# Decay by matmul, and values and exponentials moved ahead in the attention pipelines of a three-layer kernel

## The chip, the cores and the metric

The kernel runs on one core of a Trainium2 chip. A core has five engines that work side by side, each through its own queue in strict program order: TensorE (PE in the profile), VectorE (DVE), ScalarE (ACT), GpSimd (POOL) and SyncE (SP), which here only issues DMAs. They wait for each other through semaphores. The metric is the device time of one execution in microseconds (us).

## The reference

Three transformer layers run over 256 tokens of width 1024, in float32. The parts that matter here are three attentions, of which two are causal over all 256 tokens and one is a sliding window:

```python
# first layer ("M1"): forgetting attention, 6 heads, beside 4 heads of cross attention
s = einsum('bhtd,bhsd->bhts', qb, kb) * scale
s = s + c[:, :, start:end, None] - c[:, :, None, :end]     # c = cumsum(log_f), the decay
s = where(mask, s, NEG_INF)
p = softmax(s); out = einsum('bhts,bhsd->bthd', p, vb)
# second layer ("MA"): sliding window attention, 16 heads, a bias by distance, a sink per head
# third layer ("MB"): latent attention, 16 heads, rotary part, causal
```

The term `c[start:end]` is the same for all keys of a row, so the softmax does not see it; the kernel only needs minus `c` at the keys, called `nct` below (scaled by 8, since the scores are scaled by 1/8 later). Around each attention stand projections and feed-forward blocks, which are plain products.

## The kernel before, in words

All weights stream through SBUF in blocks. Each block is split into a high and a low float32r part (lines 218 and 225), and a product is three matmuls (lines 244 to 246). The stages follow each other: M1, F0, F1, MA, F2, F3, MB, F4, where F is a feed-forward stage.

An attention works on pairs of heads: 5 pairs in M1 (pairs 0 and 1 are cross attention, 2 to 4 are the forgetting heads, "fox"), 8 in MA and 8 in MB. It is a software pipeline over steps n = 0, 1, 2, ..., written out by hand for each engine:

- PE, `attention_tensor` (507): scores of pair n into banks 0 and 1 (474), what stands `between` (other transposes of the stage), the transposes of pair n-2's weights into banks 2 and 3 (487, here called the turn), and the products with the values of pair n-3 (499, here called the values).
- DVE, `attention_vector` (585): for pair n, one instruction for each 128 rows adds the mask and takes the maximum (564, here the max); it copies the scores to the pair's buffer of weights. Then the low part of the output of pair n-4 (582), and the scaling of pair n-1's weights by the reciprocal of their sum (574, 576).
- ACT, `attention_scalar` (541): copies the turned weights of pair n-2 from PSUM to SBUF (535, here the copies), takes the exponentials of pair n (523, in MA also one for the sink, 526), and copies out the output of pair n-3 (539).

The waits that tie these together:

- The scores of pair n+1 wait until the max of pair n is done (`negmax_ready`, 467), as both use banks 0 and 1.
- The buffer of weights is one of four, by head, so the max of a head of pair n waits until the same head of pair n-2 is turned (`turned_psum`, 559).
- The exponentials of a head wait for its max (521).
- The copies of a head wait for its turn (531), and until the values of the same head of the pair before are done (`o_psum`, 533), as `prob_t` has one place for each of two heads.
- The turn of pair m and the values of pair m-1 wait for both copies of pair m-1 (`turned_ready`, 481 and 493).

For the fox heads, the decay is added as part of the mask. ACT writes `nct` (6 rows by 256, line 1285); POOL stores it to DRAM (1099), loads it back to all 128 partitions (1101), and cuts it causally in two instructions (1104, 1106), after which `decay_ready` lets DVE take the max of the first fox head (653).

Of the kernel before, what the change touches and what calls it, by code (L numbers as in the profile page):

```python
# [14 lines left out]
TT = 2  # L15
# [15 lines left out]
def build(nc, i, out):  # L31
# [72 lines left out]
    with ExitStack() as ctx:  # L104
# [340 lines left out]
        class Head:  # L445
# [3 lines left out]

            def __init__(self, e, q, k, v, mask, minus_scale, tile, row, prob, causal=True, sink=None, minus_sink=None,  # L450
                         wait_tensor=None, wait_vector=None):
                self.e, self.q, self.k, self.v, self.mask, self.minus_scale = e, q, k, v, mask, minus_scale
                self.prob = prob[e % 4]
                self.tile, self.row, self.causal, self.sink = tile, row, causal, sink
                self.wait_tensor, self.wait_vector, self.minus_sink = wait_tensor, wait_vector, minus_sink
# [8 lines left out]
        def scores_tensor(pair):  # L464
            e = pair[0].e
            if e >= 2:
                nc.tensor.wait_ge(negmax_ready, e)
            for h in pair:
                if h.wait_tensor:
                    h.wait_tensor()  # L470
            for t in range(TT):
                n = pair[0].keys(t)
                for h in pair:
                    last = nc.tensor.matmul(ps[:, h.e % 2, t * TOK:t * TOK + n], h.q(t), h.k(n), start=True, stop=True, skip_group_check=True)  # L474
                    if t == TT - 1:
                        last.then_inc(scores_psum, 1)

        def turn_tensor(pair):
# [28 lines left out]
        def attention_tensor(heads, between=None):  # L507
            pairs = pairs_of(heads)
            for n in range(len(pairs) + 3):
                if n < len(pairs):  # L510
                    scores_tensor(pairs[n])
                if between:
                    between(n)
                if 2 <= n < len(pairs) + 2:
                    turn_tensor(pairs[n - 2])
                if n >= 3:
                    values_tensor(pairs[n - 3])

# [22 lines left out]
        def attention_scalar(heads, between=None):  # L541
            pairs = pairs_of(heads)
            for n in range(len(pairs) + 3):
                if between:
                    between(n)
                if 2 <= n < len(pairs) + 2:
                    for h in pairs[n - 2]:
                        turned_scalar(h)
                if n < len(pairs):
                    for h in pairs[n]:  # L550
                        exp_scalar(h)
                if n >= 3:
                    out_scalar(pairs[n - 3][1])

        def max_vector(h):
# [54 lines left out]
        ws_t = carve(6156, G, P)  # L610
        first_decay = carve(6924, H1, P)
        decay = act[:, :, :].rearrange("p a b -> p (a b)").rearrange("p (h c) -> p h c", h=H1)
        decays = nc.dram_tensor("decays", (H1, TOK), F32, kind="Internal").ap()
        decay_stored = sem("decay_stored")
        decay_landed = sem("decay_landed")
        decay_ready = sem("decay_ready")
        nct = arena[0:6, 7692:7948]
# [31 lines left out]
        def head_fox(h):  # L649
            r = (h % 2) * HD  # L650
            return Head(HM + h, lambda t: fqk[r:r + HD, h // 2, t * P:(t + 1) * P], lambda n: fqk[r:r + HD, 3 + h // 2, 0:n],
                        lambda s: fv[:, s, h * HD:(h + 1) * HD], lambda t: decay[:, h, :] if t else first_decay[:, h, :],
                        lambda t: -0.125, 3 + h // 2, r, prob_whole, wait_vector=(lambda: nc.vector.wait_ge(decay_ready, 1)) if h == 0 else None)

# [405 lines left out]
        def _(pool):  # L1060
# [26 lines left out]
            dist_pool(0)  # L1087
            dist_pool(1)
            pool.wait_ge(small_landed, 32)

            nc.gpsimd.affine_select(out=ws, in_=ws, compare_op=ALU.is_ge, fill=0.0,
                                    base=0, pattern=[[0, G], [-1, P]], channel_multiplier=1).then_inc(ws_ready, 1)
            for c in range(2, CHUNKS):
                dist_pool(c)
            pool.wait_ge(v_sumsq, 1)
            rsqrt_pool(rsv, ssv, HD, v_rstd)

            pool.wait_ge(nct_ready, 1)
            nc.gpsimd.dma_start(decays, nct).then_inc(decay_stored, 16)
            pool.wait_ge(decay_stored, 16)  # L1100
            nc.gpsimd.dma_start(decay.rearrange("p h c -> p (h c)"),
                                decays.rearrange("h c -> (h c)").unsqueeze(0).to_broadcast([P, H1 * TOK])).then_inc(decay_landed, 16)
            pool.wait_ge(decay_landed, 16)
            nc.gpsimd.affine_select(out=first_decay, in_=decay[:, :, 0:P], compare_op=ALU.is_ge, fill=NEG,
                                    base=0, pattern=[[0, H1], [-1, P]], channel_multiplier=1)
            nc.gpsimd.affine_select(out=decay[:, :, P:TOK], in_=decay[:, :, P:TOK], compare_op=ALU.is_ge, fill=NEG,
                                    base=0, pattern=[[0, H1], [-1, P]], channel_multiplier=1).then_inc(decay_ready, 1)
            add_normed_pool(0)
# [573 lines left out]
        def _(tensor):  # L1682
# [39 lines left out]
            def gated_turn(n):  # L1722
                if n == 0:
                    tensor.wait_ge(v_ready, 1)
                    tensor.wait_ge(ws_t_ready, 3)
                    for t in range(TT):
                        for g in range(G):
                            last = nc.tensor.matmul(ps[:, 6 + t, g * HD:(g + 1) * HD], ws_t[:, g, :], uv[:, t, 384 + g * HD:384 + (g + 1) * HD],
                                                    start=True, stop=True, skip_group_check=True)
                    last.then_inc(mixed_psum, 1)  # L1730
                    tensor.wait_ge(bias_out, CHUNKS)
                if n == 2:
                    tensor.wait_ge(oa_ready, 1)
# [132 lines left out]
```

## Time and profile before

| | |
|---|---|
| median of 3 runs | 1350.01 us (1349.95 to 1352.49) |
| the profiled execution's own time | 1349.95 us |
| its span, first to last instruction | 1348.2 us |
| PE busy | 1261.8 us, 94% of the span |
| DVE, ACT, POOL busy | 746.8, 607.7, 116.9 us |
| mean granted clock of TensorE | 0.977 of full speed |
| M1 attention, first scores to projection | 100.8 to 132.3 us |
| MA attention | 583.8 to 625.7 us |
| MB attention | 1084.0 to 1127.1 us |

The three attentions together take some 117 of the 1348 us. The rest is mostly long rows of products on PE. PE counts as busy while its matmuls are in the array, and the ends are modelled, so a group of matmuls in a timeline row reaches some 0.07 us into the one behind it.

### The profile page before, as it was taken

The page shows a single profiled execution, that of the slowest core. Times are in us where ns is not written, and L with a number is a line of the kernel's source. Part 1 is how long each engine was busy: PE and PEld are TensorE (multiplying, and loading weights), DVE is VectorE, ACT ScalarE, POOL GpSimd, SP SyncE. Part 2 cuts the span into 40 slices and gives each one's busy share as a digit, 9 for nine tenths or more (in the row PEclk, how much of TensorE's full clock was granted, in tenths as well). Part 3 has the DMA queues.
Part 4 walks back from the last instruction along what each step waited for, and adds up shares of the span by engine and source line. Part 5 has one row for each costly group of instructions (what it writes and reads, how often), then busy time and mean ns, then how long its engine had stood idle before and what let it go on. Part 6 is the DMA issues. An engine that isn't in the chain of part 4 may idle for free.

```text
span 1348.2 us, 21252 instructions
## 1 busy us (share of the span) xinstructions
PE 1261.8 (94%) x8850; PEld 1166.2 (86%) x8850; DVE 746.8 (55%) x932; ACT 607.7 (45%) x790; POOL 116.9 (9%) x165
## 2 busy tenths in 40 slices
PE   6997899999899999978999999999999778999998
PEld 6895899999799999856999999899998667999997
DVE  4786365555555555574555554655554674555553
ACT  6455444444443333565433334433334584433332
POOL 4441100000300000140000000100000330000000
PEclk9898999999899999988999999999999989999999
DMA  9962165556455555450455555555553312455530
GB/s 314 331 187 93 63 200 187 190 189 202 142 190 188 187 187 188 140 166 24 138 188 187 187 187 187 155 186 184 186 177 122 125 45 94 144 188 187 187 125 32
DMA packets 167267, 221.65 MB, mean 164 GB/s; under 512 B 6057, under 2 KB 148461, under 8 KB 167069
## 3 DMA queue, kind: packets, MB, share of 16 engines
q1 hardware_dynamic: 164572, 212.28, 48.9%
q0 software_dynamic: 2624, 8.37, 1.9%
q8 instruction: 51, 0.84, 0.3%
q14 instruction: 20, 0.16, 0.0%
HBM read 213.26 MB, written 7.38 MB: 164 GB/s over the span
## 4 chain that ended last, share of the span: by engine, by line
PE 66%; DVE 4%; ACT 2%; issue 1%; POOL 1%; POOLq 0%; DVEq 0%
PE ps L244 21%; PE ps L245 21%; PE ps L246 21%; PE ps L474 1%; DVE arena L564 1%; PE ps L344 1%; PE ps L487 1%; DVE x L387 1%; PE ps L499 1%; DVE arena L576 0%; DVE h_lo L365 0%; ACT h_hi L357 0%; DVE act L564 0%; ACT w_hi L218 0%; DVE w_lo L236 0%
## 5 line engine op out<-in xcount | busy, mean ns | idle before, releaser
L225 DVE TENSOR_TENSOR w_lo<-raw,w_hi 128x2048 fp32r<-128x2048 f32 x194 | 442.4, 2284 | 292.7 <-ACT w_hi L218 292.6
L218 ACT CAST w_hi<-raw 128x2048 fp32r<-128x2048 f32 x197 | 372.6, 1892 | 342.6 <-PE ps L246 331.0
L244 PE MATMUL ps<-h_hi,w_hi 128*128 128x256 f32 x1744 | 494.6, 284 | 4.8 <-DVE h_lo L365 4.8
L245 PE MATMUL ps<-h_lo,w_hi 128*128 128x256 f32 x1744 | 493.4, 283 | 0.0
L246 PE MATMUL ps<-h_hi,w_lo 128*128 128x256 f32 x1744 | 493.4, 283 | 0.0
L244 PEld LDWEIGHTS ps<-h_hi,w_hi 128*128 128x128 f32 x1744 | 334.4, 192 | 8.1 <-issue 3.2
L245 PEld LDWEIGHTS ps<-h_lo,w_hi 128*128 128x128 f32 x1744 | 334.5, 192 | 2.1
L246 PEld LDWEIGHTS ps<-h_hi,w_lo 128*128 128x128 f32 x1744 | 334.4, 192 | 0.0
L244 PE MATMUL ps<-w_hi,act_hi 128*128 128x512 f32 x480 | 187.6, 391 | 1.3 <-DVE act_lo L934 1.3
L245 PE MATMUL ps<-w_lo,act_hi 128*128 128x512 f32 x480 | 187.4, 390 | 0.0
L246 PE MATMUL ps<-w_hi,act_lo 128*128 128x512 f32 x480 | 186.7, 389 | 0.0
L244 PE MATMUL ps<-w_hi,h_hi 128*128 128x256 f32 (+3 forms) x420 | 124.6, 297 | 7.1 <-DVE h_lo L365 3.6
L245 PE MATMUL ps<-w_lo,h_hi 128*128 128x256 f32 (+3 forms) x420 | 123.1, 293 | 0.0
L246 PE MATMUL ps<-w_hi,h_lo 128*128 128x256 f32 (+3 forms) x420 | 122.8, 292 | 0.0
L244 PEld LDWEIGHTS ps<-w_hi,act_hi 128*128 128x128 f32 x480 | 90.3, 188 | 19.1 <-DVE act_lo L934 1.8
L246 PEld LDWEIGHTS ps<-w_hi,act_lo 128*128 128x128 f32 x480 | 90.1, 188 | 19.1
L245 PEld LDWEIGHTS ps<-w_lo,act_hi 128*128 128x128 f32 x480 | 90.3, 188 | 16.6
L1025 ACT ACTIVATE arena<-ps 128x512 f32<-128x512 f32 x44 | 26.3, 597 | 171.0 <-PE ps L246 171.0
L244 PEld LDWEIGHTS ps<-w_hi,h_hi 128*128 128x128 f32 x420 | 82.6, 197 | 9.9 <-issue 4.8
L309 POOL TENSOR_SCALAR rstd<-sums 128x1 f32<-128x1 f32 (+1 forms) x24 | 8.2, 343 | 928.7 <-ACT scratch L303 685.3
L245 PEld LDWEIGHTS ps<-w_lo,h_hi 128*128 128x128 f32 x420 | 82.7, 197 | 1.1
L246 PEld LDWEIGHTS ps<-w_hi,h_lo 128*128 128x128 f32 x420 | 82.6, 197 | 1.0
(222 smaller groups left out, 958.1 us busy)
## 6 DMA issues: line engine op xcount, KB each, us to landing
raw<-in_ffn_wg SPq DMA_DIRECT2D x44, 1024.0 KB, 5.3
raw<-in_ffn_wu SPq DMA_DIRECT2D x44, 1024.0 KB, 5.3
raw<-in_ffn_wd SPq DMA_DIRECT2D x44, 1024.0 KB, 4.9
raw<-in_w_ff SPq DMA_DIRECT2D x32, 1024.0 KB, 5.3
raw<-in_w_in SPq DMA_DIRECT2D x8, 1024.0 KB, 15.6
raw<-in_a_w_in SPq DMA_DIRECT2D x5, 1024.0 KB, 5.3
canvas<-act POOLq DMA_DIRECT2D x6, 688.0 KB, 12.0
raw<-in_w_out SPq DMA_DIRECT2D x4, 1024.0 KB, 6.7
```

The lines of the kernel that those rows point to most:

```text
L218: nc.scalar.copy(w_hi[:, b % RING, 0:n], raw[:, b % RAW, 0:n]).then_inc(hi_ready, 1)
L225: nc.vector.tensor_tensor(w_lo[:, b % RING, 0:n], raw[:, b % RAW, 0:n], w_hi[:, b % RING, 0:n].bitcast(F32), ALU.subtract).then_inc(lo_rea ...
L244: nc.tensor.matmul(to, still[0], moving[0], start=start, stop=False, skip_group_check=True)
L245: nc.tensor.matmul(to, still[0], moving[1], start=False, stop=False, skip_group_check=True)
L246: return nc.tensor.matmul(to, still[1], moving[0], start=False, stop=stop, skip_group_check=True)
L344: last = nc.tensor.matmul(ps[:, k // 2, col:col + P], source[:, t, k * P:(k + 1) * P], diag[:, t, :], start=True, stop=True, skip_group_ch ...
L387: nc.vector.scalar_tensor_tensor(x[:, t, :], ps[:, 4 + 2 * t:6 + 2 * t, :].rearrange("p b c -> p (b c)"), scale, x[:, t, :], ALU.mult, ALU ...
L474: last = nc.tensor.matmul(ps[:, h.e % 2, t * TOK:t * TOK + n], h.q(t), h.k(n), start=True, stop=True, skip_group_check=True)
L487: last = nc.tensor.transpose(ps[:, 2 + h.e % 2, col:col + P], h.weights(t)[:, s * P:(s + 1) * P], ident[:, :])
L499: last = nc.tensor.matmul(ps[h.row:h.row + HD, 4 + n % 2, q0:TOK], h.v(s), prob_t[:, h.e % 2, s * TOK:(s + 1) * TOK - q0], start=s == 0, s ...
L564: last = nc.vector.tensor_tensor_reduce(h.weights(t), ps[:, e % 2, t * TOK:t * TOK + n], h.mask(t), h.minus_scale(t), 3.0e38 if h.sink is ...
L1025: nc.scalar.activation(tanh_g[:, s % 2, :], ps[:, s % 2, :], ACT.Tanh, scale=0.5).then_inc(tanh_ready[st], 1)
```

## The change

Two things are changed. First, the decay of the fox heads: instead of a mask that is broadcast through DRAM, a second matmul is accumulated onto the scores. Its stationary operand is `sel`, a 6 x 128 slice that is 1 in the row of the head and 0 elsewhere, and its moving operand is `nct`. DVE then uses the constant causal mask. POOL builds `sel` early in M1, and no longer does the store, the load and the two cuts. Second, in all three attentions, PE does the values of pair n-3 ahead of the turn of pair n-2, and ACT does the exponentials of pair n and the output of pair n-3 ahead of the copies of pair n-2.

```diff
             for t in range(TT):
                 n = pair[0].keys(t)
                 for h in pair:
-                    last = nc.tensor.matmul(ps[:, h.e % 2, t * TOK:t * TOK + n], h.q(t), h.k(n), start=True, stop=True, skip_group_check=True)
-                    if t == TT - 1:
+                    last = nc.tensor.matmul(ps[:, h.e % 2, t * TOK:t * TOK + n], h.q(t), h.k(n), start=True, stop=h.extra is None,
+                                            skip_group_check=True)
+                    if t == TT - 1 and not h.extra:
                         last.then_inc(scores_psum, 1)
+                for h in pair:
+                    if h.extra:
+                        last = nc.tensor.matmul(ps[:, h.e % 2, t * TOK:t * TOK + n], h.extra[0], h.extra[1](n), start=False, stop=True,
+                                                skip_group_check=True)
+                        if t == TT - 1:
+                            last.then_inc(scores_psum, 1)
...
                 if between:
                     between(n)
+                if n >= 3:
+                    values_tensor(pairs[n - 3])
                 if 2 <= n < len(pairs) + 2:
                     turn_tensor(pairs[n - 2])
-                if n >= 3:
-                    values_tensor(pairs[n - 3])
...
-                if 2 <= n < len(pairs) + 2:
-                    for h in pairs[n - 2]:
-                        turned_scalar(h)
                 if n < len(pairs):
                     for h in pairs[n]:
                         exp_scalar(h)
                 if n >= 3:
                     out_scalar(pairs[n - 3][1])
+                if 2 <= n < len(pairs) + 2:
+                    for h in pairs[n - 2]:
+                        turned_scalar(h)
...
-        first_decay = carve(6924, H1, P)
-        decay = act[:, :, :].rearrange("p a b -> p (a b)").rearrange("p (h c) -> p h c", h=H1)
...
+        sel = arena[0:6, 6924:7692].rearrange("p (h c) -> p h c", h=H1)
...
-                        lambda s: fv[:, s, h * HD:(h + 1) * HD], lambda t: decay[:, h, :] if t else first_decay[:, h, :],
-                        lambda t: -0.125, 3 + h // 2, r, prob_whole, wait_vector=(lambda: nc.vector.wait_ge(decay_ready, 1)) if h == 0 else None)
+                        lambda s: fv[:, s, h * HD:(h + 1) * HD], lambda t: causal[:, 2 * P - t * P:3 * P],
+                        lambda t: -0.125, 3 + h // 2, r, prob_whole, extra=(sel[:, h, :], lambda n: nct[:, 0:n]))
...
+            pool_then(nc.gpsimd.memset(sel[:, :, :], 1.0))
+            nc.gpsimd.affine_select(out=sel[:, :, :], in_=sel[:, :, :], compare_op=ALU.is_equal, fill=0.0,
+                                    base=0, pattern=[[-1, H1], [0, P]], channel_multiplier=1).then_inc(tables_ready, 1)
             pool.wait_ge(small_landed, 32)
...
-            pool.wait_ge(nct_ready, 1)
-            nc.gpsimd.dma_start(decays, nct).then_inc(decay_stored, 16)
...
+                    tensor.wait_ge(nct_ready, 1)
                     tensor.wait_ge(bias_out, CHUNKS)
+                    tensor.wait_ge(tables_ready, 2)
```

On PE in M1, from the scores of pair 3 to the values of pair 1, the queue before reads as follows (L474 scores, L487 turn, L499 values):

```order
L474 MATMUL ps<-arena 128x128 x2
L474 MATMUL ps<-arena 128x256 x2
L487 MATMUL ps<-ident,scratch 128x128 x8
L499 MATMUL ps<-arena 64x256 x4
L474 MATMUL ps<-arena 128x128 x2
L474 MATMUL ps<-arena 128x256 x2
L487 MATMUL ps<-ident,scratch 128x128 x6
L499 MATMUL ps<-arena 64x256 x4
```

The same stretch of PE's queue now (L480 is the added matmul, L494 the turn, L506 the values):

```order
L474 MATMUL ps<-arena 128x128 x2
L480 MATMUL ps<-arena 128x128 x2
L474 MATMUL ps<-arena 128x256 x2
L480 MATMUL ps<-arena 128x256 x2
L506 MATMUL ps<-arena 64x256 x4
L494 MATMUL ps<-ident,scratch 128x128 x8
L474 MATMUL ps<-arena 128x128 x2
L480 MATMUL ps<-arena 128x128 x2
L474 MATMUL ps<-arena 128x256 x2
L480 MATMUL ps<-arena 128x256 x2
L506 MATMUL ps<-arena 64x256 x4
L494 MATMUL ps<-ident,scratch 128x128 x6
```

The values have moved from behind the turn to ahead of it, and each pair of fox heads has four more matmuls behind its four.

On ACT in MA, the step n = 3 before (L535 the copies of pair 1, L523 and L526 the exponentials of pair 3, L539 the output of pair 0):

```order
L535 COPY arena<-ps 128x384 x2
L523 ACTIVATE arena,small<-arena,small 128x128
L523 ACTIVATE arena,small<-arena,small 128x256
L526 ACTIVATE small<-small,keep 128x2
L523 ACTIVATE arena,small<-arena,small 128x128
L523 ACTIVATE arena,small<-arena,small 128x256
L526 ACTIVATE small<-small,keep 128x2
L539 CAST h_hi<-ps 128x256
```

The same step now (L530 and L533 the exponentials, L546 the output, L542 the copies):

```order
L530 ACTIVATE arena,small<-arena,small 128x128
L530 ACTIVATE arena,small<-arena,small 128x256
L533 ACTIVATE small<-small,keep 128x2
L530 ACTIVATE arena,small<-arena,small 128x128
L530 ACTIVATE arena,small<-arena,small 128x256
L533 ACTIVATE small<-small,keep 128x2
L546 CAST h_hi<-ps 128x256
L542 COPY arena<-ps 128x384 x2
```

The two copies have moved from the head of the step to its end, behind seven other instructions of ACT.

## Rows read from the trace of the kernel before

**Rows 1.** The page, part 4: the chain that ended last, by engine.

```profile
PE 66%; DVE 4%; ACT 2%; issue 1%; POOL 1%; POOLq 0%; DVEq 0%
```

**Rows 2.** Waits, whole run: engine, line, whom for, us in all, times, longest.

```profile
ACT arena L535 <- PE ps L499: 14.1, 13, 2.9
...
PE ps L474 <- DVE small L564: 12.7, 14, 4.0
```

**Rows 3.** Timeline of PE in MA: start, us, engine, line, op, tiles, count [idle before].

```profile
590.62 1.65 PE L474 MATMUL ps<-arena 64*128 64x128 f32 x8 [4.00 <-DVE small L564]
...
595.43 0.90 PE L487 MATMUL ps<-ident,act 128*128 128x128 f32 x3
...
609.33 0.52 PE L487 MATMUL ps<-ident,act 128*128 128x128 f32 x3 [0.35 <-DVE act L576]
...
610.57 0.87 PE L499 MATMUL ps<-arena 128*64 128x256 f32 x8
611.60 0.93 PE L474 MATMUL ps<-arena 64*128 64x128 f32 x8 [0.15 <-DVE small L564]
...
616.42 0.52 PE L487 MATMUL ps<-ident,act 128*128 128x128 f32 x3 [1.43 <-DVE act L576]
...
624.14 1.55 PE L499 MATMUL ps<-arena 128*64 128x256 f32 x8 [1.00 <-ACT arena L535]
```

**Rows 4.** Timeline of ACT in MA.

```profile
608.73 0.41 ACT L523 ACTIVATE arena<-arena,small 128x128 f32<-128x128 f32 x1
...
610.87 0.35 ACT L539 CAST h_hi<-ps 128x256 fp32r<-128x256 f32 x1
611.53 0.86 ACT L535 COPY arena<-ps 128x384 f32<-128x384 f32 x2 [0.31 <-PE ps L499]
```

**Rows 5.** Timeline of DVE in MA.

```profile
609.98 0.35 DVE L564 CUSTOM_DVE_ANT_0 act<-ps,arena,small 128x128 f32<-128x128 f32 x1
...
610.66 0.09 DVE L564 DVE_READ_ACCUMULATOR2_ANT small<- 128x1 f32 x1
```

**Rows 6.** Timeline of PE and ACT in MB.

```profile
1095.61 0.49 PE L487 MATMUL ps<-ident,act 128*128 128x128 f32 x3
...
1106.90 0.41 ACT L523 ACTIVATE act<-act,small 128x128 f32<-128x128 f32 x1
...
1108.66 0.36 ACT L539 CAST h_hi<-ps 128x256 fp32r<-128x256 f32 x1
...
1120.70 0.52 PE L487 MATMUL ps<-ident,act 128*128 128x128 f32 x3 [2.25 <-DVE act L576]
...
1126.29 0.87 PE L499 MATMUL ps<-arena 128*64 128x256 f32 x8 [1.00 <-ACT arena L535]
```

**Rows 7.** Timeline of PE in M1.

```profile
114.68 1.70 PE L487 MATMUL ps<-ident,scratch 128*128 128x128 f32 x8
...
121.45 0.93 PE L474 MATMUL ps<-arena 64*128 64x128 f32 x8 [1.09 <-DVE small L564]
...
125.34 1.12 PE L487 MATMUL ps<-ident,scratch 128*128 128x128 f32 x6 [1.01 <-ACT arena L535]
126.38 0.87 PE L499 MATMUL ps<-arena 128*64 128x256 f32 x8
...
132.26 0.39 PE L244 MATMUL ps<-w_hi,h_hi 128*128 128x256 f32 x1
```

**Rows 8.** Timeline of POOL and DVE in M1: the decay's way.

```profile
103.82 0.62 POOL L1099 DMA_DIRECT2D decays<-arena  x1 [1.93 <-ACT arena L1285]
...
113.99 0.86 POOL L1106 TENSOR_SCALAR_AFFINE_SELECT act<-act 128x768 f32<-128x768 f32 x1
...
115.87 0.29 DVE L564 CUSTOM_DVE_ANT_0 scratch<-ps,arena 128x128 f32<-128x128 f32 x1 [2.71 <-PE ps L487]
```

**Rows 9.** Windows of PE: stretch, us, busy (instructions), granted clock, DMA share, GB/s.

```profile
588.00:592.00 4.00, 1.38 (x8) 0.50 0.40 110
...
1120.00:1124.00 4.00, 2.25 (x17) 1.00 0.60 244
```

More of the change, by code:

```diff
@@ L445, in build, with __init__ @@
         class Head:
-            def __init__(self, e, q, k, v, mask, minus_scale, tile, row, prob, causal=True, sink=None, minus_sink=None,
+            def __init__(self, e, q, k, v, mask, minus_scale, tile, row, prob, causal=True, extra=None, sink=None, minus_sink=None,
                          wait_tensor=None, wait_vector=None):
@@ L453, in __init__ @@
                 self.prob = prob[e % 4]
-                self.tile, self.row, self.causal, self.sink = tile, row, causal, sink
+                self.tile, self.row, self.causal, self.extra, self.sink = tile, row, causal, extra, sink
                 self.wait_tensor, self.wait_vector, self.minus_sink = wait_tensor, wait_vector, minus_sink
@@ L610, in build @@
         ws_t = carve(6156, G, P)
-        first_decay = carve(6924, H1, P)
-        decay = act[:, :, :].rearrange("p a b -> p (a b)").rearrange("p (h c) -> p h c", h=H1)
[L613 to L616, printed above, removed]
+        sel = arena[0:6, 6924:7692].rearrange("p (h c) -> p h c", h=H1)
         nct = arena[0:6, 7692:7948]
@@ L1096, in _ @@
             rsqrt_pool(rsv, ssv, HD, v_rstd)
-            pool.wait_ge(nct_ready, 1)
-            nc.gpsimd.dma_start(decays, nct).then_inc(decay_stored, 16)
[L1100 to L1107, printed above, removed]
             add_normed_pool(0)
```

## The prediction, written before the changed kernel was run

> **What bounds the kernel now.** I read the page first, then the waits, then the timeline of each engine through the three attentions. By the page's chain, PE holds 66% of the path that sets the end and no other engine over 4% [rows 1]; most of that is products, which the change does not touch. So only the stretches count in which PE waits for the pipelines of the attentions. The waits name two there: ACT's copies wait 14.1 us in 13 waits for the values, and PE's scores 12.7 us for the max (a further part of that wait is booked on the weight loads) [rows 2]. Both waits stand on the pieces that the change reorders.
>
> The timelines show how fast each pipeline turns over. I measure it from the turn of pair 0 to the turn of the pair whose turn first has no exponentials left beside it. In MA that is from 595.43 to 616.42, 20.99 us for six rounds, 3.5 us each [rows 3]. In MB it is 1095.61 to 1120.70, 25.09 us for six, 4.2 each [rows 6]. In M1 it is 114.68 to 125.34, 10.66 us for three [rows 7]. Behind that comes the drain: two more values, one more turn, and in all it takes 6.9 us in M1 (125.34 to 132.26) [rows 7], 6.4 in MB (1120.70 to 1126.29, and 0.8 for the last values) [rows 6] and 9.3 in MA (616.42 to 624.14 and 1.55) [rows 3]. MA's drain is longer only because its matmuls run at half clock: the same eight records take 1.55 us there and 0.87 in the rounds [rows 3].
>
> **The decay.** Store, load and cuts run from 103.82 to 114.85 (113.99 and 0.86). The first fox max starts at 115.87, and what released it is PE's turn, 1.0 us behind the decay [rows 8]. The turn is still there in the new order, so removing the round trip gives nothing. Its cover is that 1.0 us: it would have counted only if the turn had come earlier.
>
> What is added is four matmuls for each of three fox pairs. The trace has no matmul of this shape (6 rows onto 128 columns of the array, 128 and 256 moved). The nearest row is the scores of the same pair, with the same columns on both sides: 0.93 us [rows 7]. From below it is 0 (hidden under a wait for ACT), from above twice that, at half clock, 1.9 us. For pair 2 it stands ahead of the turn of pair 0, and that on the path: 0.9 us, which I take. For pairs 3 and 4 PE waits for ACT's copies anyway in the new order (below), and I take nothing; without that cover it would be 1.9 us more. The new masks are read by the same DVE instruction. `sel` takes POOL some 1.6 us early in M1, at worst a delay of as much in a chain that does not end at the attention; I take 0. `nct` is ready before POOL's store at 103.82 [rows 8], and the new wait for it stands behind the mixing matmuls; what is queued behind it on PE, the scores of pair 1, comes later than that, so 0.
>
> **The order.** Now follow one turn. Before, PE turned pair n-2 right after the scores, and did the values of pair n-3 behind it, while DVE took the max of pair n. ACT made the copies first and the exponentials behind them. So the copies of one round and the exponentials ran beside what the turn had released, and neither waited for the other.
>
> After the change, a ring closes over all engines. The turn of pair n-2 frees the buffer for the max of pair n. The exponentials of pair n wait for that max. The copies of pair n-2 stand behind these exponentials, although their turn has long been done. The values of pair n-2 wait for the copies, and now stand ahead of the turn of pair n-1, which has all that it needs. The round is therefore the sum of its parts, for MA:
>
> - from the end of the first head's turn to its max 0.13 us (609.33 and 0.52, then 609.98), and the max itself 0.77 (609.98 to 610.66 and 0.09) [rows 3, 5];
> - the handover to ACT, some 0.05, and the exponentials of both heads with the sinks 2.14 (608.73 to 610.87) [rows 4];
> - the output, 0.35 long but 0.3 until the next can start, and the copies 0.86 [rows 4];
> - the handover to PE 0.07, the values 0.80 (0.87 less the overlap), and the first head's turn 0.5 [rows 3].
>
> That is 5.62 us. Six rounds make 33.7 in place of 20.99: +12.7 us.
>
> In MB there are no sinks, and the exponentials take 1.76 (1106.90 to 1108.66) [rows 6]. The other parts are the same, so the round is 5.24 and six make 31.4 in place of 25.09: +6.3. The transposes of the next queries and keys and their copies are on neither side of the ring: PE does them while ACT takes the exponentials, and ACT's four copies of 1.4 us in all end before the next max. M1 has the same round without sinks, 5.24, and 0.3 once for the wider heads of the cross attention: 3 x 5.24 + 0.3 = 16.0 in place of 10.66, so +5.4, and 0.9 for the added matmul.
>
> Not all is loss. In the drain no exponentials are left, and the new order is the better one: the copy of the first head runs beside the turn of the second, where before both waited for the values behind it. From a turn to the next it is 0.75 (the turn) + 0.5 (the copy of the second head and the wait for it) + 0.15 + 0.80 (values) = 2.2 where the trace has 3.2. Two of these make 4.4 in place of 6.9 in M1 and 6.4 in MB: -2.5 and -2.0. For MA at half clock, with 1.5 for a turn and for the values, it is 7.2 in place of 9.3: -2.1.
>
> The sum at the clocks of before: M1 +0.9 +5.4 -2.5 = 3.8; MA 12.7 -2.1 = 10.6; MB 6.3 -2.0 = 4.3. Together +18.7 us.
>
> **The clock.** The last round of each attention has no scores in it. PE then waits from the end of the turn until the copies: a round less turn and values, 5.24 - 1.55 = 3.7 us in M1 and MB, and 4.1 in MA. A gap of 4.00 us stands in the trace ahead of the scores at 590.62, and the granted clock around it is 0.50, the lower of the two levels (1.2 in place of 2.4 GHz) [rows 3, 9]. A gap of 2.25 us at 1120.70 left it at 1.00 [rows 6, 9]. The new gap is nearer to the first. Where the clock falls, values, drain and the first products run at half: the drain takes 7.2 in place of 4.4, and the values and turn before it 1.1 more, some 3.9 if it lasted through. I take 2.3 for each of M1 and MB, since PE is busy again and the clock should come back on the way, and nothing in MA, whose drain was at half already. Bounds: 0 and 3.9 each. With it the sum is +23.3 us.
>
> The profiled execution took 1349.95 us, its span 1348.2 and 1.75 around it. It is within 0.1 us of the median of the runs, so the forecast for that is the same number: 1349.95 + 23.3 = 1373.3, say 1373 us.
>
> **The rivals.**
>
> A, the clock does not fall in M1 and MB: the gap of 3.7 us is short of 4.00, and there is no row between 2.25 and it. Then +18.7, 1369 us.
>
> B, in MA the clock is low through the rounds. PE works there only 0.93 + 0.87 + 1.0 = 2.8 of 5.6 us, less than now, with gaps of about 1.3 and 1.7 us in each round. For: the clock was 0.50 in a stretch with 1.38 of 4 us busy [rows 9]. Against: 2.25 of 4 us at full clock in MB, and that is 56% beside 50% here. In a round, the values would take 0.7 and the first turn 0.3 more, so +1.0 for each of six rounds, and +6 on the forecast: 1379 us. The Trainium skill ("TensorE: Matmul & The Clock Gate", section "HAM oscillation — how this bites in real kernels") tells of a kernel whose PE waits between groups of matmuls and throttles anew in every pass. By that rule this rival would hold; the trace so far agrees only for the 4.00 us gap.
>
> C, the orders cost next to nothing: the ring is there only if the max really waits for the turn and the copies can't pass the exponentials. If one half of it were slack, say the max's buffer were free early, the copies would come in time, PE's order alone would shift work that is as long one way as the other, and only the 0.9 us of the added matmul and a few tenths for each round would stay: 1352 us. Against it stands the wait at 115.87, which shows a max released by a turn [rows 8], and the same in each round of MB.
>
> D, faster. The gain of the drain holds and the rounds lose nothing: ACT's 14.1 us of waits for the values [rows 2] would be the bound, and the exponentials would fill them. Then M1, MA and MB give 2.5 + 2.1 + 2.0 = 6.6 less 0.9, so 1344 us. It decides from the point where the exponentials end before the turn of their own step. But they can't start before it, by the buffer, so this holds only where the buffer does not bind.
>
> **How the numbers follow.** The forecast has 0.52, A 0.22, B 0.16, C 0.05, D 0.05. The forecast's own range, by the bounds of the clock, the hidden matmuls and 0.2 us of error in each of fifteen rounds, is 1367 to 1379. A and B lie about within it. The range that should hold 8 of 10 is 1360 to 1384; it leaves out C and D, and 0.1 for ring parts that overlap more than I count. What differs by under 0.2%, 2.7 us, a measurement of this kernel can't tell from no change. C at 1352 lies within that, with half of its chance taken as slower. So slower 0.93, same 0.03, faster 0.04.
>
> **What would show it.** Right: in the changed trace, the turns of MA lie 5.6 us apart, those of MB and M1's fox pairs 5.2. ACT's copies are released by nothing (they come right behind the output), and the waits of PE's values for ACT's copies grow to some 1.5 us each in MA. The span from the last values to the first products is what it was. The wait of 14.1 us for the values is gone from the copies. Half clock stands in the windows behind the last exponentials of M1 and MB; if it is 1.00 there, A. If it is 0.5 in the middle of MA, B. Wrong: the distances between the turns are those of before, or the copies run before the exponentials have ended; a long wait of the max for the scores of a fox pair would mean that the added matmuls are not hidden.

## The result and the profile after

The changed kernel takes 1387.6 us (median of four runs, 1386.47 to 1389.51), against 1351.1 for the kernel before beside it: a ratio of 1.027, 95% interval 1.025 to 1.029. It is slower, as forecast, but by 36 us where 23 were forecast, and outside the range. The profiled execution took 1387.43 us, 37.5 more than that of before.

All of it lies in the three attentions. From the first scores of each to the first product behind it, in the profiled executions:

| | before | changed | difference | forecast |
|---|---|---|---|---|
| M1 | 31.4 us | 46.4 us | +15.0 | 3.8 and 2.3 for the clock |
| MA | 41.9 | 57.9 | +16.1 | 10.6 |
| MB | 43.1 | 49.3 | +6.3 | 4.3 and 2.3 |

The three differences sum to 37.4 us. The waits of the changed kernel, in the form of [rows 2] (engine, line, whom for, us in all, times, longest; L542 is the copies, L506 the values, L474 the scores, L571 the max):

```profile
PEld ps L506 <- ACT arena L542: 27.3, 18, 4.0
...
PE ps L506 <- ACT arena L542: 20.5, 15, 3.6
PE ps L474 <- DVE small L571: 19.9, 14, 4.0
```

ACT's 14.1 us of waits for the values are gone, as they had to be. In their place PE's values now wait for ACT's copies, 20.5 us, and the scores wait longer for the max, 19.9 against 12.7.

Two rounds of MA in the changed kernel, PE's timeline (L494 is the turn):

```profile
632.47 0.93 PE L474 MATMUL ps<-arena 64*128 64x128 f32 x8 [0.99 <-DVE small L571]
635.06 1.55 PE L506 MATMUL ps<-arena 128*64 128x256 f32 x8 [1.67 <-ACT arena L542]
636.54 0.90 PE L494 MATMUL ps<-ident,act 128*128 128x128 f32 x3
637.24 0.85 PE L494 MATMUL ps<-ident,arena 128*128 128x128 f32 x3
639.07 0.93 PE L474 MATMUL ps<-arena 64*128 64x128 f32 x8 [0.99 <-DVE small L571]
641.66 1.54 PE L506 MATMUL ps<-arena 128*64 128x256 f32 x8 [1.67 <-ACT arena L542]
643.13 1.54 PE L494 MATMUL ps<-ident,arena 128*128 128x128 f32 x6
648.25 1.31 PE L506 MATMUL ps<-arena 128*64 128x256 f32 x8 [3.58 <-ACT arena L542]
```

The scores wait for the max, the values for the copies, and the turn comes right behind the values: the ring of the forecast. But the round is 6.60 us (632.47 to 639.07), not 5.6: values and turn take 1.55 us each where [rows 3] has 0.87 for the values in a round, half clock. The scores of the same two rounds take 0.93 us, which is full clock, so from here on the clock changed between its two levels within a round; from 608 to 628 us it was at 0.50 throughout. Over the whole attention of MA the granted clock was 0.64.

ACT in one of these rounds:

```profile
638.38 0.40 ACT L530 ACTIVATE act<-act,small 128x128 f32<-128x128 f32 x1 [3.37 <-DVE small L571]
...
640.77 0.84 ACT L542 COPY arena<-ps 128x384 f32<-128x384 f32 x2
```

It waited 3.37 us for the max before it could take an exponential. By the end of that wait the turned weights of the pair lay ready to be copied, those of the first head for 1 us (its turn starts at 636.54 and takes 0.90), but ACT copied them only at 640.77, behind the exponentials. That is the cost of the new order in ACT's queue.

M1 looks different. Its PE (L480 is the added matmul):

```profile
118.88 0.80 PE L474 MATMUL ps<-arena 64*128 64x128 f32 x4 [0.85 <-DVE small L571]
119.61 1.22 PE L480 MATMUL ps<-arena 6*128 6x128 f32 x4
120.75 1.23 PE L474 MATMUL ps<-arena 64*128 64x256 f32 x4
121.91 2.07 PE L480 MATMUL ps<-arena 6*128 6x256 f32 x4
123.91 1.97 PE L506 MATMUL ps<-arena 128*64 128x256 f32 x8
125.81 1.97 PE L494 MATMUL ps<-ident,scratch 128*128 128x128 f32 x8
128.63 0.80 PE L474 MATMUL ps<-arena 64*128 64x128 f32 x4 [0.84 <-DVE small L571]
```

The round is 9.75 us (118.88 to 128.63), and PE waits in it for 0.84 us only. The values of these two rounds do not wait for ACT at all. So here it is not the ring through ACT that sets the round but PE itself, with the added matmuls at 3.3 us for a pair of heads (1.22 and 2.07), where its scores, of the same columns, take 2.0 (0.80 and 1.23). And PE is at half clock from 112 to 136 us, although it is busy for nearly all of it.

### The profile page after: what moved, and what is told of

The parts are those of the page before. It is cut to its first block, busy times and chain, and to the rows that moved or that the text cites. A ratio compares the mean times of both kernels' runs of the same rounds, so it can differ in the third digit from the quotient of the medians.

```text
span 1385.4 us, 21297 instructions
## 1 busy us (share of the span) xinstructions
PE 1286.3 (93%) x8874; PEld 1181.4 (85%) x8874; DVE 748.0 (54%) x932; ACT 608.6 (44%) x790; POOL 115.1 (8%) x163
## 4 chain that ended last, share of the span: by engine, by line
PE 65%; ACT 3%; DVE 3%; issue 1%; POOL 1%; POOLq 0%; DVEq 0%; ACTq 0%
PE ps L244 20%; PE ps L245 20%; PE ps L246 20%; PE ps L506 1%; PE ps L474 1%; PE ps L494 1%; ACT arena L530 1%; PE ps L344 1%; ACT arena L542 1%; DVE x L387 1%; DVE arena L571 0%; DVE h_lo L365 0%; ACT h_hi L357 0%; DVE act L571 0%; ACT w_hi L218 0%
## 5 line engine op out<-in xcount | busy, mean ns | idle before, releaser
L245 PEld LDWEIGHTS ps<-w_lo,act_hi 128*128 128x128 f32 x480 | 90.3, 188 | 16.6
```

Source lines behind the costliest of these rows:

```text
L245: nc.tensor.matmul(to, still[0], moving[1], start=False, stop=False, skip_group_check=True)
```

## The experiments

Four parts had to be told apart: the decay, PE's order, ACT's order, and the clock. Lengths of attentions are those of the profiled executions, measured as in the table above. MB has a length that varies with no part of the change: from its first scores to its first turn it takes 11.6 us in some profiled executions and 15.5 in others (the clock comes back sooner or later there; e5 and e11 lie at 11.5 and 13.4), so for MB the rounds are compared, or what follows the first turn. M1 varies too, but less: from its first scores to its first turn it takes 13.5 to 15.0 us in the six profiled executions without the added matmuls (before, e2, e3, e4, e5, e10).

### e1, only the decay by matmul

```diff
 # the changed kernel, with both orders as before
-                if n >= 3:
-                    values_tensor(pairs[n - 3])
                 if 2 <= n < len(pairs) + 2:
                     turn_tensor(pairs[n - 2])
+                if n >= 3:
+                    values_tensor(pairs[n - 3])
 # and on ACT the copies ahead of exponentials and output
```

> The decay by added matmuls, both orders as before. In the changed kernel the four added matmuls of a fox pair take 3.3 us at half clock, where I had priced them at 0.93. My theory: the excess of M1 over the forecast (15 us lost where 6 were expected) is these matmuls, priced too low, because the two heads of a pair both use the same six rows and so do not run side by side as the scores of a pair do; that price stands ahead of every turn of a fox pair. Then M1's attention grows here by 3 to 10 us (1.3 us for a pair at full clock, 3.2 at half), MA and MB stay at 35.1 and 43.1 us, and the time is 1355 us (1353 to 1361). Rival: the excess is the orders and the low clock they bring; then the added matmuls cost about 1 us here and the time is 1351.

Measured: 1367.9 us, ratio 1.012 (1.0075 to 1.016). M1 takes 43.2 us, 11.7 more than before; MA 43.2. The decay alone costs more than the upper end that I had given it, and most of the excess in M1; 3.9 us of the rest is MB's way to its first turn, 15.5 us here. Windows of PE through it (stretch, us, busy, granted clock, DMA share, GB/s):

```profile
112.00:116.00 4.00, 3.24 (x13) 0.50 0.00 0
116.00:120.00 4.00, 4.00 (x15) 0.50 0.00 0
120.00:124.00 4.00, 3.15 (x15) 0.50 0.02 4
124.00:128.00 4.00, 4.00 (x13) 0.50 0.00 0
128.00:132.00 4.00, 4.00 (x25) 0.70 0.00 0
```

PE is busy 14.4 of 16 us and the clock stays at its lower level. In the timeline of e1 the added matmuls of one pair take 1.22 and 2.07 us at half clock, those of the last pair, at full clock, 0.71 and 1.13.

### e2, only the two orders

```diff
 # the kernel before, with the two hunks of the change in attention_tensor and attention_scalar
```

> Both new orders, the decay through DRAM as before. My theory: MA's attention takes 51 us and MB's 49 as in the changed kernel (16 and 6 us more than before), and M1's grows only by the ring, 4 to 6 us, in place of 15: time 1377 us (1374 to 1380). Rival (the orders and the low clock explain M1 as well): M1 grows by 13 to 15 here too and the time is 1385 to 1387.

Measured: 1383.3 us (1377.5 to 1387.0), ratio 1.024 (1.020 to 1.029); the profiled execution took 1377.5. M1 takes 37.0 us, 5.5 more than before, MA 56.2, and MB's rounds are 5.37 us. So the prediction's sum for M1 comes near without the decay: +2.9 of rounds less drain and 2.3 of clock had been forecast, 5.2. In its parts the rounds are longer than forecast, 5.63 to 5.75 us and not 5.24. The median is above what I expected of the sum, and the four runs spread over 9 us, as do the thirteen of the kernel before that stand beside them (1346.7 to 1356.6); the lengths are what tells the theories apart.

Orders and decay do not quite add up in M1: 5.5 and 11.7 make 17.2, and both together cost 15.0. But 1.4 us of that difference stands ahead of the first turn, where the orders can't act: that stretch takes 17.4 us in e1 and 15.7 in the changed kernel, with the same instructions. Behind the first turn it is 5.9 and 8.2 against 13.2 together. The 0.9 us left would fit that PE's values no longer wait for ACT beside the added matmuls, so that part of the one loss lies inside the other; it is too small to show it.

### e3 and e4, one order each

```diff
 # e3, on the kernel before: PE alone
+                if n >= 3:
+                    values_tensor(pairs[n - 3])
                 if 2 <= n < len(pairs) + 2:
                     turn_tensor(pairs[n - 2])
-                if n >= 3:
-                    values_tensor(pairs[n - 3])
 # e4, on the kernel before: ACT alone, the copies behind exponentials and output
```

> Only PE's values ahead of its turn; ACT's copies stand ahead of the exponentials as before. My theory: the loss needs the copies behind the exponentials, since that puts the exponentials into the ring. Here a round is longer by the values of 0.8 us only where PE's turn was what DVE waited for (MB), and in the drain a little is won. MB +1 to +2 us, MA -1 to +1, M1 about 0: time 1351 us (1349 to 1355). Rival (PE's order alone carries the loss, since it delays each turn): half of the loss or more, over 1362 us.

> Only ACT's copies behind exponentials and output; PE turns first and takes the values behind, as before. My theory: the copies come late just as in the changed kernel, only the 0.8 us of values are not ahead of the turn. By the parts of the ring: MA 5.0 to 5.5 us for a round at half clock, M1 4.6, MB 4.5. Sum +10 to +17, time 1363 us (1358 to 1368). Rival (the loss comes with PE's order): 1350 to 1353.

Measured: e3 1351.5 us, ratio 0.999 (0.997 to 1.001); e4 1371.1 us, ratio 1.016 (1.011 to 1.022), above the 1368 to which its range went. In the whole time PE's order by itself costs nothing, and ACT's carries the larger part of the loss. Stage by stage it is not that simple:

| round, us | before | e3 (PE) | e4 (ACT) | e2 (both) |
|---|---|---|---|---|
| MA | 3.5 | 3.8 | 4.8 to 5.1 | 6.6 |
| MB, first four | 4.42 | 5.37 | 4.42 | 5.37 |
| MB, last two | 3.55, 3.87 | 4.50, 3.42 | 4.36, 4.41 | 5.22, 5.89 |
| MB, from the first turn on | 31.5 | 34.0 | 35.7 | 37.7 |

In MA the two orders reinforce each other, as the ring says (about 1 us of the 6.6 is the clock, see e8). In the first four rounds of MB, ACT's order does nothing, and PE's alone gives the whole of the longer round. Here is why, from PE's timeline in MB of the changed kernel:

```profile
1134.05 1.58 PE L474 MATMUL ps<-arena 96*128 96x128 f32 x8 [1.32 <-DVE small L571]
...
1136.43 0.87 PE L506 MATMUL ps<-arena 128*64 128x256 f32 x8
1137.23 0.55 PE L494 MATMUL ps<-ident,act 128*128 128x128 f32 x3
1137.62 0.49 PE L494 MATMUL ps<-ident,arena 128*128 128x128 f32 x3
1139.42 1.58 PE L474 MATMUL ps<-arena 96*128 96x128 f32 x8 [1.32 <-DVE small L571]
...
1152.38 0.87 PE L506 MATMUL ps<-arena 128*64 128x256 f32 x8 [0.64 <-ACT arena L542]
1153.18 0.88 PE L494 MATMUL ps<-ident,arena 128*128 128x128 f32 x6
1157.59 1.55 PE L506 MATMUL ps<-arena 128*64 128x256 f32 x8 [3.54 <-ACT arena L542]
```

The values at 1136.43 wait for nothing. PE goes without a break from the scores through the transposes of the next pair's queries and keys (left out at the dots) and the values to the turn, then DVE's max, then the next scores: the ring is PE's own queue and the max, and the copies are in time. The values ahead of the turn put 0.8 us into it. My ring through ACT came out at 5.24 us beside it, nearly the same number from the wrong chain.

In the last two rounds no queries and keys are left to transpose, and the ring through ACT is there: the values at 1152.38 and 1157.59 wait for its copies. The fifth round takes 5.2 us, as that ring was summed, and the sixth 5.9 with the values at half clock. These two are half of what MB's rounds lose (3.7 of 7.4 us). In them and in the drain ACT's order costs 4.2 us by itself (e4). PE's order, with what the drain gives back, costs 2.5 (e3).

That e3 still comes out even is the drain: 4.6 us in M1, 5.0 in MA and 4.6 in MB, where before has 6.9, 9.2 and 6.4.

### e6 and e7, what the added matmuls cost and what they do to the clock

```diff
 # e6, on e1: sel and nct a second time, on rows 64 to 69, for the odd heads
+        sel2 = arena[64:70, 6924:7692].rearrange("p (h c) -> p h c", h=H1)
+        nct2 = arena[64:70, 7692:7948]
...
+            nc.scalar.activation(nct2, ps[0:6, 4, 0:256], ACT.Copy, scale=-8.0).then_inc(nct_ready, 1)
 # e7, on e1: both on all 128 rows, zeros from row 6 on
-        sel = arena[0:6, 6924:7692].rearrange("p (h c) -> p h c", h=H1)
+        sel = carve(6924, H1, P)
+        nct_all = arena[:, 7692:7948]
```

> The decay by matmul with the orders of before, as in e1, but sel and nct stand twice, on rows 0 to 5 for even heads and 64 to 69 for odd ones, so that the two added matmuls of a pair use different rows of the array, as its scores do. Theory (the rows are shared, so the two heads' matmuls run one behind the other): four scores records of a pair take 0.80 and 1.23 us at half clock, the four added ones 1.22 and 2.07; on separate rows they take what the scores take, so 1.2 us less for a pair at half clock, M1's attention comes down from 43.2 to about 39 us if the clock stays low and to 35 if it rises, time 1356 to 1362 us. Rival (the price is that of a six-row matmul as such): the added matmuls keep their 1.22 and 2.07 us and the time stays at 1366.

> As e1, but sel and nct are taken on all 128 rows, with zeros from row 6 on. In e1 the granted clock stayed at 0.50 from 108 to 128 us, with PE busy 17.3 of 20 us; with the decay through DRAM it was back at 1.00 from 116. Theory (matmuls on six rows do not bring the clock back): on 128 rows it is at 1.00 from 116 to 120 us on, the added matmuls take 0.6 and 1.1 us, and M1's attention 35 to 38 us, time 1356 to 1360. Rival (it is how the work is spread, or that the operands are mostly zeros, and the rows have no part in it): clock and time as in e1, 1366 us.

Measured: e6 1358.3 us, ratio 1.008 (1.005 to 1.012), M1 39.5 us; e7 1355.8 us, ratio 1.004 (1.002 to 1.006), M1 34.6 us. Both theories hold. First e6, two added groups and the scores between them, at half clock:

```profile
112.48 0.80 PE L480 MATMUL ps<-arena 6*128 6x128 f32 x4
113.21 1.23 PE L474 MATMUL ps<-arena 64*128 64x256 f32 x4
114.36 1.22 PE L480 MATMUL ps<-arena 6*128 6x256 f32 x4
```

On separate rows the added matmuls take 0.80 and 1.22 us, what the scores of the same columns take (0.80 and 1.23), and in e1 on the same rows 1.22 and 2.07. So, by these times, the two heads of a pair run side by side in the array when they use different rows, and one behind the other when they share them. The scores of M1 always had their two heads on rows 0 to 63 and 64 to 127.

Then e7. Its matmuls keep the longer price, but the clock comes back:

```profile
112.00:116.00 4.00, 4.00 (x14) 0.51 0.00 0
116.00:120.00 4.00, 3.04 (x25) 1.00 0.00 0
120.00:124.00 4.00, 4.00 (x30) 1.00 0.01 4
```

The same instructions, with the same columns, on 128 rows of which 122 hold zeros, stand in a stretch at 1.00 from 116 us on, where e1 is at 0.50 until 128, and they then take 0.71 and 1.13 us. e6, on six rows, was at 0.50 until 124 and at 0.55 to 128. In both profiled executions with 128 rows (e7, e11) the clock came back at about 116. From 120 to 124 us it was at 0.50 in all five with six-row matmuls (the changed kernel, e1, e6, e8, e9) and at 1.00 in the other eight, with or without the new orders.

### e11, the changed kernel with 128 rows

```diff
 # e7, with both new orders
```

> The changed kernel with sel and nct on 128 rows, zeros from row 6 on. In the changed kernel M1's attention takes 46.4 us, with only the orders 37.0, with only the decay 43.2, and with the decay on 128 rows 34.6. Theory (what M1 loses to the decay is mostly the low clock that six-row matmuls leave, and orders and decay hold PE in one ring, so they add up only in part): M1 37 to 40 us, time 1378 to 1381. Rival (with the waits of the new orders the clock stays low whatever the rows): above 44 us and 1385.

Measured: 1383.2 us (1378.9 to 1389.3), ratio 1.023 (1.019 to 1.027), between what the two theories had it at. M1 takes 39.4 us, 7.0 less than in the changed kernel. PE's values in the fox rounds still wait for nothing, and the second of these rounds is 5.8 us long at full clock. The clock is at 1.00 from 116 to 132, and then falls behind the last long wait, 3.41 us. The median moved less than M1 did, by 4.4 us. Runs of this kernel differ by 10, and the profiled one, 1387.35 us, is not shorter than that of the changed kernel: MB takes 3.7 us longer in it, its way to the first turn and its drain at half clock.

### e8, fillers on PE in MA

```diff
 # on the changed kernel, in MA
+                    if 3 <= n < 8:
+                        filler(5)
...
+                def filler(count):
+                    for f in range(count):
+                        nc.tensor.transpose(ps[:, 6, f % 4 * P:(f % 4 + 1) * P], ident[:, :], ident[:, :])
...
+                attention_tensor(heads_a, late_turns, lambda n: filler(4) if 3 <= n < 7 else None)
 # and attention_tensor calls the last of these behind the turn of each step
```

> The changed kernel with filler transposes on PE in MA: five behind the scores of steps 3 to 7 and four behind the turn of steps 3 to 6, into a PSUM bank that nobody reads. In the changed kernel MA's rounds are 6.6 us long, at half clock. Theory (the rounds are 5.6 us of handovers between the engines, and 1.0 us is the clock, which is low because PE waits in every round): the fillers bring it to 1.00 from the second or third round on, rounds come down to 5.4 to 5.7 us, MA's attention from 57.9 to 53 to 56 us, and the time is 2 to 4 us less than the changed kernel, 1384 us. Rival (the clock is not what lengthens the rounds): 6.6 us or more, and a time above 1388.

Measured: 1390.8 us (1380.0 to 1394.7), ratio 1.028 (1.023 to 1.033). As a time it decides nothing, for its runs lie 15 us apart, and the profiled one had a slow drain in every attention. What decides is a round in it at full clock (L1800 is the filler):

```profile
641.29 0.87 PE L506 MATMUL ps<-arena 128*64 128x256 f32 x8 [0.97 <-ACT arena L544]
642.09 0.55 PE L494 MATMUL ps<-ident,act 128*128 128x128 f32 x3
642.48 0.49 PE L494 MATMUL ps<-ident,arena 128*128 128x128 f32 x3
642.80 0.60 PE L1800 MATMUL ps<-ident 128*128 128x128 f32 x4
644.27 0.93 PE L474 MATMUL ps<-arena 64*128 64x128 f32 x8 [0.87 <-DVE small L573]
645.13 0.76 PE L1800 MATMUL ps<-ident 128*128 128x128 f32 x5
646.86 0.87 PE L506 MATMUL ps<-arena 128*64 128x256 f32 x8 [0.97 <-ACT arena L544]
```

From values to values it is 5.57 us (641.29 to 646.86), with every wait still there. So 5.6 us is the ring, and the other 1.0 us of the changed kernel's 6.6 is the clock. The clock was at 0.50 until 624 us, then between 0.74 and 1.00 in the windows of 4 us through the rounds, and MA took 55.3 us in place of 57.9.

### e9, eight buffers in MA

```diff
 # on the changed kernel: the weights of MA's heads in eight buffers, four of them in scratch
-                self.prob = prob[e % 4]
+                self.prob = prob[e % self.depth]
...
+        prob_eight = prob_causal + [scratch[:, 1024 + 384 * n:1408 + 384 * n] for n in range(4)]
 # and the max waits for the turn of eight heads ago
```

> The changed kernel with eight buffers for the weights in MA in place of four, so that the max of pair n no longer waits for the turn of pair n-2 but for that of pair n-4. M1 and MB are as in the changed kernel. Theory (the ring closes through the buffer): max and exponentials of pair n run beside values and turn, the ring opens, the rounds of MA fall from 6.6 to 3.6 to 4.4 us, MA's attention from 57.9 to 43 to 48 us and the time to 1373 to 1378 us. Rival (the copies behind the exponentials lengthen the round whatever the buffer does): 6 us or more, time above 1384.

Measured: 1371.6 us, ratio 1.015 (1.012 to 1.018), 16 us less than the changed kernel. MA takes 39.4 us, less than expected and less than the 41.9 of before. PE in two rounds (L508 is the values, L496 the turn, L476 the scores):

```profile
628.84 0.87 PE L508 MATMUL ps<-arena 128*64 128x256 f32 x8 [0.87 <-ACT arena L544]
629.64 0.55 PE L496 MATMUL ps<-ident,act 128*128 128x128 f32 x3
630.03 0.49 PE L496 MATMUL ps<-ident,arena 128*128 128x128 f32 x3
630.45 0.93 PE L476 MATMUL ps<-arena 64*128 64x128 f32 x8
632.23 0.87 PE L508 MATMUL ps<-arena 128*64 128x256 f32 x8 [0.86 <-ACT arena L544]
```

The scores wait for nothing any more, since the max no longer waits for a turn, and the round is 3.39 us. The wait in the ring was the one for the buffer, and both new orders, so costly with four buffers, give a shorter MA with eight than the kernel before has. What is gained is the drain, 4.6 us in place of 9.2. The six rounds together take 23.2 us, more than the 21.0 of before, as the first is 5.4 us long. (The old orders with eight buffers were not tried, so how much of the gain the buffers would give alone is open.)

### e5 and e10, two versions that beat both kernels

```diff
 # e5, on the kernel before: PE
+                if n >= 3 and n >= len(pairs):
+                    values_tensor(pairs[n - 3])
                 if 2 <= n < len(pairs) + 2:
                     turn_tensor(pairs[n - 2])
-                if n >= 3:
+                if 3 <= n < len(pairs):
                     values_tensor(pairs[n - 3])
 # and on ACT the output ahead of the copies from n = len(pairs) on
 # e10: e5's order in M1 and MB, e9's buffers and both new orders in MA
```

> The kernel of before with the new orders only in the drain, from the step on in which no exponentials are left: there PE takes the values ahead of the turn, and ACT the output ahead of the copies. Theory (the orders are good where no exponentials stand between a turn and its copies): the drains go from 6.9, 9.2 and 6.4 us to 4.6, 5 to 7 and 4.6, some 6 us in all, and nothing else moves: 1344 to 1346 us, ratio 0.996. Rival (the drain was waiting for something else, such as the weights' scaling on DVE): within 1 us of before.

> The decay through DRAM and the orders of before in M1 and MB except in the drain (as in e5), and in MA both new orders with eight buffers (as in e9). In e9 MA's attention took 39.4 us where before has 41.9. Theory: M1 2.3 us less, MA 2.4, MB 1.8, together 6.5 less, 1344 us. It beats both kernels but e5 only if MA's rounds of 3.4 us hold. Rival (e9's gain in MA was the clock of that one run): MA 42 us or more, 1346 to 1348.

Measured: e5 1343.7 us, ratio 0.994 (0.992 to 0.996); e10 1341.4 us, ratio 0.992 (0.990 to 0.994). The drains of e5 take 5.3, 5.7 and 4.7 us, 6.7 less in all than before's. What stands ahead of them is 4.1 us longer in its profiled execution, in part because the turn that opens the drain now stands behind the values. So the three attentions are 2.6 us shorter there (113.7 and 116.4), while the medians lie 9 apart; where the rest is gained no run shows. In e10 the three are 6.3 us shorter, and MA takes 37.8 us, its rounds 3.3 to 3.4 behind a first one of 4.7. PE's values there, in the drain:

```profile
618.93 0.87 PE L501 MATMUL ps<-arena 128*64 128x256 f32 x8 [0.62 <-ACT arena L540]
619.73 0.87 PE L489 MATMUL ps<-ident,arena 128*128 128x128 f32 x6
621.22 0.87 PE L501 MATMUL ps<-arena 128*64 128x256 f32 x8 [0.62 <-ACT arena L540]
```

A pair takes 2.3 us (618.93 to 621.22), where [rows 7] has 3.2 from a turn to the next.

## Why the prediction was wrong in size

By stages, the forecast and the lengths are 6.1 and 15.0 us in M1, 10.6 and 16.1 in MA, 6.6 and 6.3 in MB. The miss lies in M1, in the price of the added matmuls and the low clock that goes with them, and in MA, in the clock.

**The direction and the ring in MA hold.** The turns of MA were to lie 5.6 us apart at full clock. They lie 6.6 apart at half clock, and 5.57 in e8 where the clock was full. e9 shows that the ring closes through the buffer. The rounds of e2 and e8 follow from the parts that were summed, and so does that of e9: with the ring open, exponentials, output and copies are left, 2.14, 0.3 and 0.86, which is 3.3 where 3.39 is measured.

**The clock in MA, the forecast's first miss.** This was rival B, with 0.16: the clock stays low through MA's rounds, +6 us. MA lost 16.1 us where 10.6 and 6 make 16.6. I had held against it a window in MB with 2.25 of 4 us busy at full clock. What I did not see is the level from which MA starts: the 4.00 us gap in [rows 3] puts the clock to 0.50 ahead of the rounds, and the question was whether rounds with two gaps each bring it back, not whether they would make it fall. In the kernel before, the window from 596 to 600 us was at 0.84 and the next at 1.00; in the changed kernel all five windows of 4 us from 608 to 628 were at 0.50, with PE busy 2.4 to 3.4 us in each, and none after them in MA was at 1.00. The kernel on the page of the Trainium skill that the prediction quoted ("TensorE: Matmul & The Clock Gate", section "HAM oscillation — how this bites in real kernels") throttles anew behind waits of some 3 to 5 us. The prediction's gaps were to be 1.3 and 1.7 us, so it was too much to say that B would hold by that rule. The trace shows the clock lost with shorter gaps than those: in the rounds from 632 us on, with gaps of 0.99 and 1.67 us, the scores run at full clock and the values behind them at half.

**The price of the added matmul, the second miss.** The step that failed is "the nearest row is the scores of the same pair": 0.93 us, from 0 to 1.9. They cost 1.7 to 1.8 us at full clock and 3.3 at half. Two things were wrong in it. The scores of M1 are two heads side by side on different rows; the added matmuls share their rows. The row to go by stood in the same trace: the scores of MB use 96 of the 128 rows, so that its two heads share rows, and take 1.58 us for the same columns. And the doubling at half clock was then taken from the wrong base. Nor was the work hidden under the wait for ACT, for which the prediction took nothing for pairs 3 and 4: with 3.3 us for each pair, and in e11 with 1.8, PE's values wait for nothing, and PE only for the max.

**The clock in M1, the third.** I took 2.3 us for it, behind the last exponentials. It also stayed at 0.50 from 112 to 136 us, and e1, e6 and e7 show that this comes with the matmuls on six rows. The prediction had no term for it. e11 against the changed kernel prices it at 7.0 us of M1's 15.0.

**MB came out near, by a step that was half wrong.** Forecast 4.3 and 2.3, measured 6.3: the rounds took 7.4 us more and the drain 1.2 less. But I had said that the transposes of queries and keys are on neither side of the ring, and that it closes through ACT. For four of the six rounds e4 says no: with ACT's order alone they stay at 4.42. There it closes through PE's own queue and the max, and the transposes are in it. That my sum, 5.24, lies near the measured 5.37 is chance. In the fifth and sixth round it does close through ACT.

**What held.** The round trip of the decay was hidden: nothing is seen to be gained by its removal. In e1 the first fox scores stand 11.1 us behind M1's first scores, before 10.9, and the turn behind them is later by the added matmuls. The gap of the last round, forecast at 3.7 to 4.1 us, was 3.3 to 3.6, and the clock fell with it: the values behind it take 1.55 us in M1 and MB. The drain of MA takes 7.18 us, forecast 7.2, and e5, with the new order in the drains alone, is faster than the kernel before beside it, 1343.7 against 1352.6 us. `sel` cost POOL 1.9 us, where 1.6 was estimated, at 42 us, and M1's first scores came at 100.5 us, where they came at 100.8 before. C and D are out.

## What to carry to other kernels

In a pipeline over in-order queues, ask of each reordering which instruction now stands ahead of one whose input is ready, and follow that wait through the buffers until it comes back to itself: the length of that ring is the new round, and a second set of buffers may open it and turn a loss into a gain. Sum the ring for each stage apart, through the engine that waits and through the one that is simply full, since the longer of the two decides. An order that is bad in the steady state can be right in the drain, so write the two apart. Price a small matmul by a row that shares its rows of the array in the same way, and at the clock that the stretch will have.

## What the runs showed of the hardware

- Two float32 matmuls of the same columns take 1.22 us (four records, 256 columns, half clock) on rows 0 to 5 and 64 to 69, and 2.07 us when both are on rows 0 to 5.
- With matmuls on six rows among the others, the granted clock stayed at 0.50 through 14.4 of 16 us of busy PE. With the same matmuls on 128 rows it was at 1.00 from 116 us on. Zeros in 122 of the rows did not prevent that. What it is in the six rows that matters was not tried further; five profiled executions have six rows, two have 128.
- A gap of 3.1 to 3.9 us on PE late in an attention was followed by matmuls at half clock in every profiled execution that has one (changed, e2, e8, e9, e11), and so were gaps of 3.09 and 2.73 us in e4. Gaps of 2.25 us in MB (before, e1, e6, e7) and 2.40 in M1 (e4) were not. The length of one gap does not settle it: in M1 of the kernel before, the clock was at 0.50 from 106 to 108 us behind a gap of 2.10 (PE starts again at 104.06), and in MA of the changed kernel the values at 635.06 run at half behind one of 1.67.
